# Three modulations move from layer 0's mixers to layer 1's first recurrence steps, and three waits change place

**Trace summary.** How to read it: one execution, slowest core, us unless ns; L and a number is a source line. 1 busy time by engine, 2 the same in 40 slices (tenths; PEclk the granted TensorE clock), 3 DMA queues, 4 the chain that set the end, 5 groups by cost and what they waited for, 6 DMA issues and landing times. The chain is left out here.

```text
span 2027.0 us, 27892 instructions
## 1 busy us (share of the span) xinstructions
PE 1635.7 (81%) x9474; PEld 876.9 (43%) x9474; DVE 541.1 (27%) x1341; ACT 406.7 (20%) x698; POOL 205.0 (10%) x265
## 2 busy tenths in 40 slices
PE   5999988889778777777776979888859877777774
PEld 3445544434444333333333545554635433333332
DVE  3254732454421000000102144534441001000112
ACT  3331241342411010101012231242221101011011
POOL 2043201000000000000001023100000000000001
PEclk9999997989989999999998888988869999999997
DMA  9822321441679999999998212111159999999993
GB/s 383 293 107 102 126 82 43 192 182 63 261 283 400 411 413 407 408 405 413 405 400 327 107 42 84 42 42 42 63 226 412 412 417 419 416 409 413 416 419 139
DMA packets 86300, 538.39 MB, mean 266 GB/s; under 512 B 12152, under 2 KB 13240, under 8 KB 26208
## 3 DMA queue, kind: packets, MB, share of 16 engines
q1 hardware_dynamic: 69312, 494.44, 60.2%
q0 software_dynamic: 9936, 30.57, 4.5%
q10 hardware_dynamic: 6992, 12.62, 1.6%
HBM read 511.33 MB, written 26.25 MB: 265 GB/s over the span
## 5 line engine op out<-in xcount | busy, mean ns | idle before, releaser
L637 PE MATMUL bank<-ring,featT 128*64 128x256 f32 (+1 forms) x2560 | 372.3, 437 | 101.0 <-DMA ring<-in_w_expert 74.7
L637 PEld LDWEIGHTS bank<-ring,featT 128*64 128x64 f32 x2560 | 177.2, 140 | 285.2 <-DMA ring<-in_w_expert 134.1
L637 PE MATMUL bank<-featT 128*64 128x512 f32 (+5 forms) x1248 | 250.5, 499 | 47.9 <-DVE featT L2009 23.6
L637 PE MATMUL bank<-hT,ring 128*128 128x512 f32 (+1 forms) x672 | 269.9, 561 | 11.1 <-ACT hT L1090 11.1
L2004 DVE TENSOR_TENSOR featT<-featT,bank 128x256 f32<-128x256 f32 x64 | 27.0, 421 | 855.6 <-PE bank L637 855.6
L637 PEld LDWEIGHTS bank<-hT,ring 128*128 128x128 f32 x672 | 133.0, 202 | 136.8 <-issue 130.0
L637 PEld LDWEIGHTS bank<-featT 128*64 128x64 f32 (+2 forms) x1248 | 100.2, 148 | 164.5 <-issue 71.5
L637 PE MATMUL bank<-ring,hT 128*128 128x512 f32 (+1 forms) x256 | 103.1, 557 | 0.0
L637 PE MATMUL bank<-scratch,featT 128*64 128x256 f32 x512 | 64.7, 396 | 38.6 <-DMA scratch<-in_w_expert 38.6
L637 PE MATMUL bank<-featT,ring 128*128 128x512 f32 (+1 forms) x256 | 91.9, 506 | 4.0 <-ACTq L1187 2.2
L1345 POOL TENSOR_TENSOR inv_rms<-mean_sq,minus_half 128x8 f32<-128x8 f32 x22 | 36.1, 1646 | 531.1 <-DVEq L1471 531.1
(11 more groups left out here) (245 smaller groups left out, 1676.2 us busy)
## 6 DMA issues: line engine op xcount, KB each, us to landing
ring<-in_w_expert SPq DMA_DIRECT2D x192, 1024.0 KB, 27.9
featT<-in_w_expert SPq DMA_DIRECT2D x96, 1024.0 KB, 28.8
ring<-in_w_mod SPq DMA_DIRECT2D x48, 1024.0 KB, 7.4
vtok<-in_w_expert SPq DMA_DIRECT2D x32, 1024.0 KB, 28.1
Wst<-in_w_expert SPq DMA_DIRECT2D x32, 1024.0 KB, 28.4
scratch<-in_w_expert SPq DMA_DIRECT2D x32, 1024.0 KB, 28.4
ring<-in_w_in SPq DMA_DIRECT2D x28, 1024.0 KB, 8.4
y_rows<-zeros POOLq DMA_DIRECT2D x1, 12288.0 KB, 48.3
```

The lines of the kernel that those rows point to most:

```text
L637: return pe.matmul(out, lhsT, rhs, start=start, stop=stop, skip_group_check=True, **kw)
```

**Starting point.**

| | before |
|---|---|
| time, median of 3 runs | 2031.16 us (2029.14 to 2031.36) |
| the profiled execution: time | 2028.81 us |
| the profiled execution: span | 2027.0 us |
| mean granted TensorE clock | 0.934 |
| TensorE matmul busy | 1635.7 us (81%) |
| VectorE, ScalarE, GpSimd busy | 541.1, 406.7, 205.0 us |

**Reference program.**

```python
mod = jnp.dot(jax.nn.silu(c), w_mod) + b_mod            # 6 x 1024 columns a layer
sh1, sc1, g1, sh2, sc2, g2 = jnp.split(mod[:, None, :], 6, axis=-1)
h = modulate(rms_norm(x, norm1_g), sh1, sc1)
p = split_columns(jnp.dot(h, w_in))
# four mixers: retention, GQA, HGRN2 (the recurrence), differential attention
x = x + g1 * jnp.dot(jnp.concatenate([o_ret, o_gqa, o_hg, o_df], axis=-1), w_out)
h2 = modulate(rms_norm(x, norm2_g), sh2, sc2).reshape(b * t, d)
y = routed_moe(h2, router_w, router_bias, moe_w_gate, moe_w_up, moe_w_down)   # top 2 of 32 experts
x = x + g2 * y.reshape(b, t, d)
```

**Change tried.** Layer 0 does 11 modulations beside its mixers where it did 14, and the slots of those left are others; the units after them move up, and the last three of layer 1, (1, 9) to (1, 11), are done in layer 1's slots 1, 2 and 4. The side items of slot 0 (layer 0) and of slots 0 and 1 (layer 1) go ahead of the first step on TensorE; the wait for the small inputs goes from before the projections to there. The two last turns of layer 0 go from before the "idx" product to behind it, with VectorE's additions, and VectorE reads the block count before it waits for that product.

```diff
+EARLY_SLOTS = (1, 2)
...
-MOD_AFTER = MOD_LATER[17:]
-MOD_SIDE, MOD_LAST = MOD_LATER[:14], MOD_LATER[14:17]
+MOD_SIDE, MOD_LAST, MOD_AFTER, MOD_NEXT = MOD_LATER[:11], MOD_LATER[11:14], MOD_LATER[14:17], MOD_LATER[17:]
...
-        mods = [4, 5, 11, 17, 18] + [GQA_SLOT + x for x in (0, 6, 8, 12, 15)] + [df + x for x in (0, 2, 4, 6)]
+        mods = [4, 10, 17, 23] + [GQA_SLOT + x for x in (4, 8, 12, 15)] + [df + x for x in (1, 3, 5)]
...
-        mods, gss = [], 7
+        mods, gss = [1, 2, 4], 7
...
-    for slot, lu in zip(mods, MOD_SIDE):
+    for slot, lu in zip(mods, MOD_NEXT if L else MOD_SIDE):
         slots[slot].append(("mod", *lu))
         slots[slot + 1].append(("mod_rows", *lu))
         slots[slot + 2].append(("modT", *lu))
...
                     mod_turn(0, 3)
-                    pe.wait_ge(sem("small_in"), 16 * SMALL_LOADS)
...
+                if L == 0:
+                    pe.wait_ge(sem("small_in"), 16 * SMALL_LOADS)
+                for slot in range(EARLY_SLOTS[L]):
+                    side(slot)
                 for j in range(2):
...
-                        side(m)
+                        if m >= EARLY_SLOTS[L]:
+                            side(m)
...
-                modulate_columns(last_mods(L, "pos"))
                 ps = begin(L, "idx")
...
                 end(ins, (L, "idx"))
+                modulate_columns(last_mods(L, "idx"))
...
-                if L == 0:
-                    for lu in MOD_LAST[1:]:
-                        mod_add(*lu)
+                n = dve.value_load(be_i[0:1, MAXB:MAXB + 1], min_val=2, max_val=nb)
                 key = (L, "idx")
                 wait_full(dve, key)
...
-                n = dve.value_load(be_i[0:1, MAXB:MAXB + 1], min_val=2, max_val=nb)
                 base = ring_loads[L]
...
                 index_column(1, 1)
+                if L == 0:
+                    for lu in MOD_LAST[1:]:
+                        mod_add(*lu)
```

More of the change, by code:

```diff
@@ L162, in side_items @@
         slots[GQA_SLOT + 3 + x].append(("osb", x))
-    assert L or len(mods) == len(MOD_SIDE)
-    for slot, lu in zip(mods, MOD_SIDE):
+    for slot, lu in zip(mods, MOD_NEXT if L else MOD_SIDE):
         slots[slot].append(("mod", *lu))
@@ L243 @@
 LAST_MODS = {
-    "out": [("mod", 0)], "ss2b": [("modT", 0)], "h2t": [("mod", 1), ("mod", 2)], "pos": [("modT", 1), ("modT", 2)]}
+    "out": [("mod", 0)], "ss2b": [("modT", 0)], "h2t": [("mod", 1), ("mod", 2)], "idx": [("modT", 1), ("modT", 2)]}
 AFTER_MODS = {
@@ L280, in plan_jobs @@
                 jobs += mod_jobs(mods_after(("first", "second")[n]))
+        for slot in range(EARLY_SLOTS[L]):
+            jobs += side_jobs(L, slot)
         for m in range(LEVEL_STEPS):
             j, lev = divmod(m, LEVELS_ALL)
-            jobs += [(L, "hl", j, lev, hh) for hh in range(2)] + side_jobs(L, m)
+            jobs += [(L, "hl", j, lev, hh) for hh in range(2)] + (side_jobs(L, m) if m >= EARLY_SLOTS[L] else [])
             if lev == LEVELS_ALL - 1:
@@ L297, in plan_jobs @@
             jobs += [(L, "h2t", i, half) for half in range(2)]
-        jobs += mod_jobs(last_mods(L, "h2t")) + [(L, "pos")] + mod_jobs(last_mods(L, "pos")) + [(L, "idx")]
+        jobs += mod_jobs(last_mods(L, "h2t")) + [(L, "pos"), (L, "idx")] + mod_jobs(last_mods(L, "idx"))
         if L == 0:
@@ L978, in _ @@
                 end(ins, (L, "idx"))
+                modulate_columns(last_mods(L, "idx"))
                 pe.sem_inc(sem("turned", L), 2)
                 for b in range(8):
-                    done = sum(1 for x in range(job_number[(L, "idx")] + 1) if x % 8 == b)
+                    done = sum(1 for x in range(job_number[(L, "idx")] + 1 + len(last_mods(L, "idx"))) if x % 8 == b)
                     pe.wait_ge(free[b], done)
```

**After the run.** About level: a run takes 0.3% less time than it did.

The changed kernel takes 2026.53 us (median of 19 runs, 2019.08 to 2031.07), the kernel before 2031.22 us beside it (19 runs, 2025.60 to 2040.94). The ratio is 0.997 with a 95% interval of 0.9957 to 0.9984: 6 us faster, between 3 and 9. (The ratio isn't the quotient of the two medians, which lie 4.7 us apart.) The profiled execution took 2023.24 us.

A forecast was written before the change was run, and what follows sets the result against it. The prediction took TensorE to set the pace of both layers' mixers, with time saved there reaching the end one for one. Terms: 2031.2 - 5 - 3 - 0.8 = 2022.4 us; predicted 2022.5 us, between 2016 and 2028.

The forecast's parts named there:

- Layer 1 wins 3 us: Layer 1's mixer: filled first-step wait and restart, less a new wait and three added modulations with turns, win 3 us.
- the filled wait less a new one: Layer 1's first recurrence steps: 8.56 us wait filled, 11 us with the slow restart, less 3 us of new wait.
- The slow restart of 2.6 us: Layer 1, projection behind the first step's wait: took 9.73 us against 7.13; the 2.6 us should mostly go.
- the price of the three modulations: Layer 1: three modulations at 1.92 us and three turns at 0.63, 7.7 us; one modulation fits an existing wait.
- Layer 0 wins 5 us: Layer 0's mixers: a filled wait of 2.32 us and three dropped modulations with turns, counted as 3, win 5 us.
- The filled wait of 2.32 us: Layer 0: the change fills its wait of 2.32 us.
- the three modulations dropped there: Layer 0's recurrence and attentions: 7.7 us with turns, counted as 3 because some only lengthens waits for VectorE and ScalarE.
- In layer 1 I count 0.8 us: Layer 1's gather: VectorE's block-count read, holding the index column back 1.20 us, goes ahead of the wait; 0.8 us won.
- layer 0's gather hung on the store of the token rows: Layer 0's gather: started 3.4 us after the index column, so something else, probably the token rows' store, held it.
- Both mixers follow VectorE's and ScalarE's pace: Rival, both layers: layer 0 wins only 2.3 us, layer 1 pays 7.7 and gets 2.6 back; 2034 us; slower 0.06.

**Why the prediction was right, and where not.**

Forecast were 2022.5 us, between 2016 and 2028, and faster by over 0.2%. Measured were 2026.53 us, at 0.997 (0.9957 to 0.9984). The direction and the range held; that the win is over 0.2% is likely, but the interval doesn't make it sure. The win was 6 us where 8.7 were forecast, and the terms behind it were not the ones I gave. That the sum came this near is luck in part: layer 1 brought nothing where 3 us were forecast, and in the traces layer 0 brought 6 where 5 were.

The main cause of the result: putting the first slots' projections and one modulation (TensorE's product with one unit of modulation weights) ahead of layer 1's first recurrence step fills a wait of 8.56 us, and the three modulations moved into that layer give the win back there. With the early items alone, no modulation moved, the kernel ran at 0.9935 of the time before; with the modulations moved alone at 1.0017; both together, as the change has them, at 0.997. In layer 1, from its projections to the recurrence's first value product, the traces show 120.30 us before, 110.94 with the early items alone, 130.48 with the modulations alone, and 121.02 with both: 9.4 won, 10 lost. Of the 10 us, 7.04 are a wait for the third modulation's weights. With the three modulations spread to other slots of the same recurrence that wait is gone and the kernel runs at 0.9926. To the recurrence's end, the second value product, the three modulations then cost 3.8 us (171.29 against 167.54 with the early items alone), where they cost 10.1 in the changed kernel (177.63). So layer 1 ends where it was, and the 6 us that are left are layer 0's, in the traces almost all in its stage of retention and attentions (230.34 us against 236.23).

Point by point:

- "Layer 1 wins 3 us": this step failed; the trace shows 0.7 us lost. Its first half, the filled wait less a new one, had the right size, 8 us forecast and 9.4 measured with the early items alone, but not in all its terms. The wait did fill, and the new waits behind the first steps were 1.90 and 1.64 us with the early items alone and 1.90 in the changed kernel, where I had taken 3. The slow restart of 2.6 us, which was to go, moved behind the new waits: with the early items alone the third projection took 9.72 us, and in the changed kernel a modulation took 2.99 us where 1.92 are usual. Wrong was the price of the three modulations: I counted TensorE's time, 7.7 us, of which one modulation was to be free, and didn't ask when their weights can be loaded. A new unit in a ring of buffers stands in the loading order too. Each of the three pushes the later loads one unit back, and the third got the buffers of the projection right ahead of it, so its load began when it was needed.
- "Layer 0 wins 5 us": the size was nearly right, the terms not. The filled wait of 2.32 us was counted in full and brought 1.3 us with the early items alone (206.05 us against 207.37 from the projections to the recurrence's end) and 0.2 in the changed kernel. Of the three modulations dropped there, counted at 3 us together, two stood in the recurrence and brought nothing that shows: the steps without them waited 3.0 us for VectorE. One modulation and two turns (a modulation's row made into columns) stood in the stage of retention and attentions, 3.2 us of TensorE's work, and that stage got some 5 us shorter: it took 230.34 us in the changed kernel and 229.29, 232.36 and 232.38 in the other three with this part, against 235.24 to 237.07 without it. The modulations that stayed have other slots too; how much of the 5 us that is was not tried.
- "In layer 1 I count 0.8 us", for the gather: it was 0.5 us, in all four kernels that have it and in none that hasn't. That layer 0's gather hung on the store of the token rows was right: VectorE's idle time ahead of the column fell by 0.86 us, and the gather went on starting 10.2 to 10.9 us after the last of these stores began, in all eight kernels.
- "Both mixers follow VectorE's and ScalarE's pace", the way to 2034 us: VectorE does hold layer 0's recurrence, where two modulations fewer changed nothing. In layer 1 it doesn't: when the early items ran ahead, TensorE's waits for VectorE's factors up to the first value product fell from 13.8 to 6.5 us in all.

The slow restart, by the granted clock (stretch, length, busy time of TensorE, its weight loads, VectorE, ScalarE and GpSimd, then granted clock, DMA share, GB/s). The kernel before, behind its wait of 8.56 us and one projection later; the changed kernel, in the two projections that run without a wait ahead:

```profile
1181.90:1186.70 4.80, 4.80 (x8) 2.16 (x7) 2.13 (x5) 0.03 (x1) 2.69 (x7) 0.50 0.00 0
...
1192.20:1199.20 7.00, 7.00 (x18) 2.94 (x16) 2.22 (x5) 0.68 (x2) 1.75 (x4) 1.00 0.00 0
```

```profile
1166.00:1180.00 14.00, 14.00 (x36) 5.88 (x39) 9.01 (x18) 7.42 (x13) 3.41 (x8) 1.00 0.38 150
...
1212.00:1216.00 4.00, 3.95 (x24) 1.22 (x26) 0.00 (x0) 0.34 (x1) 0.00 (x0) 0.60 1.02 432
```

After the wait the clock is granted at 0.50, the 1.2 GHz level, and the projection takes 9.73 us where the next takes 7.13. So a wait costs more than itself: the third modulation, behind its 7.04 us, ran at 0.60 and took 3.48 us where 1.92 are usual. Filling the long wait didn't save the slow stretch by itself: with the early items alone, the waits of 1.90 and 1.64 us were followed by a granted clock of 0.50 from 1193.7 to 1198.4 us, and the projection there took 9.72 us. The Trainium skill, "TensorE: Matmul & The Clock Gate", section "Part 1: The HAM clock gate", names the same two levels, 1.2 GHz after idling and 2.4 GHz when busy; these rows agree.

The Trainium skill, "DMA: Bandwidth & Descriptors", section "Rules for kernel authors", says to issue a DMA early and wait on it late. The traces agree: in the changed kernel a load issued at 1204.66 us with its user next in line cost 7.04 us, and in the kernel with the modulations spread one issued at 1207.64 us for a user at 1229.24 us cost nothing.

What stays open: the totals of the two kernels without early items, measured on two different chips, each against the kernel before. With everything but the early items, that is with the modulations moved, TensorE's wait for the small inputs moved, and layer 0's two turns and VectorE's read of the block count moved about the index product, the kernel ran at 0.9988 (0.9976 to 1.0), with the modulations alone at 1.0017 (1.0002 to 1.0032), though the small inputs' wait alone measured 1.0003 and the part about the index product alone 1.0007. Their stages in layer 1 agree (130.34 and 130.48 us). So the share of the early items is sure in the stages and in the kernel that has them alone; by the totals their share within the change is less sure.

**What to carry to other kernels.**

When work that needs its own weights is moved, move it through the loading order too: write down, for each new unit, whose buffers it takes and who reads those last, and place its use far enough behind that reader for the load to land. A wait that is made can cost more than its length, as the work behind it ran slowly here; a long wait that is filled need not give that back, as two short ones were followed by the same slow stretch. And try the parts of a change alone: here one part alone won twice what the whole did.

**What the hardware showed that I had not expected.**

The same instructions ran at different clocks in different executions, with the same idle time ahead. Layer 0's projections and recurrence took 207.37 us in the kernel before and 211.64 in the kernel in which only the part about the index product was moved, whose code up to there is the same. A modulation in both, on TensorE's timeline (two rows behind an equal idle of 1.57 us), and the granted clock around it; first the kernel before:

```profile
199.99 0.67 PE L637 MATMUL bank<-featT,mats 128*128 128x256 f32 x2 [1.57 <-DVE featT L1582]
...
201.61 1.92 PE L637 MATMUL bank<-ring,ccs 128*32 128x512 f32 x16
```

```profile
200.00:204.50 4.50, 4.50 (x50) 2.49 (x50) 4.06 (x9) 0.00 (x0) 1.47 (x2) 1.00 0.01 4
```

and the kernel with only the index product's part moved:

```profile
202.20 1.19 PE L637 MATMUL bank<-featT,mats 128*128 128x256 f32 x2 [1.57 <-DVE featT L1582]
...
205.23 3.26 PE L637 MATMUL bank<-ring,ccs 128*32 128x512 f32 x16
```

```profile
202.20:208.40 6.20, 6.20 (x34) 2.64 (x34) 5.58 (x11) 0.00 (x0) 1.49 (x2) 0.53 0.01 3
```

The same wait of 1.57 us was followed by the full clock in one execution and by half of it in the other. The same shows on a whole stage. From layer 1's first value product to its position product the kernel before took 240.31 us and the kernel with the modulations moved alone 233.74, with the same work and waits there; TensorE was busy for 200.8 us at a mean granted clock of 0.89 in the one and for 194.1 us at 0.92 in the other. One stage of one trace is therefore good to some 4 to 7 us only, about the size of this change, and terms were read from several kernels where that could be done.
